# Split buffers handed over to weight prefetch, and four state-space chunks moved into the last group, in a hybrid SSD / sparse-attention block on eight cores

### What is the reference?

```python
h = rms_norm(x, g_norm_mix)
z, xbc, dt_raw, q, kv, att_g, mix_g = split(h @ w_in)
xs, bm, cm = split(silu(causal_dwconv(xbc)))              # 8 groups of the state-space branch
y = ssd_chunked(xs, dt, a, bm, cm) + d_skip * xs
y = rms_norm_by_group(y * silu(z), g_ssm_norm)
y_ssm = y @ w_ssm_branch                                  # 2048 x 1024
y_att = attention(q, kv, ...) @ w_attn_branch
x = x + (sigmoid(g_ssm) * y_ssm + sigmoid(g_att) * y_att) @ w_o
x = x + square(relu(rms_norm(x, g_norm_mlp) @ w_up)) @ w_down   # 1024 x 4096 and back
out = rms_norm(x, g_norm_final)
```

### What was edited?

The groups use two pairs of split buffers in place of three; the third pair becomes two more prefetch places, open from the groups on. A third new place is the one that held the transposed queries, open after the attention; `of`, which lay there, moves. So `MORE, MID, FREED` go from 1, 7, 14 to 3, 8, 12. The first four chunks of the state-space branch are loaded and multiplied inside the last group, two ahead of its third unit and two ahead of its fourth. The loads of `x_own` and `g_final`, which are read in the tail, are issued after the last group's output is gated, where they were issued in the fifth group.

```diff
 SSM_ORDER = [(0, 0), (0, 1), (0, 2), (0, 3), (1, 0), (1, 1), (1, 2), (1, 3),
              (0, 4), (0, 5), (0, 6), (1, 4), (1, 5), (0, 7), (1, 6), (1, 7)]
+SSM_EARLY = 4
...
-RING, MORE, MID, LATE, FREED = 14, 1, 7, 1, 14
+RING, MORE, MID, LATE, FREED = 14, 3, 8, 1, 12
...
+def slot(n):
+    return n % SPLITS if n < N_GRP else (n - N_GRP) % 2
+
+def split_before(n):
+    return n - SPLITS if n < N_GRP else n - 2 if n >= N_GRP + 2 else (N_GRP - SPLITS, N_GRP - SPLITS + 1)[n - N_GRP]
...
-        order += [i, i + 1, i + 2, i + 3] + att[:2] + [i + 4, i + 5, i + 6] + att[2:] + [i + 7]
-    order += [I_SSM[b][k] for b, k in SSM_ORDER]
+        ssm = [I_SSM[b][k] for b, k in SSM_ORDER[:SSM_EARLY]] if g == GROUPS - 1 else []
+        order += [i, i + 1, i + 2, i + 3] + att[:2] + ssm[:2] + [i + 4, i + 5, i + 6] + att[2:] + ssm[2:] + [i + 7]
+    order += [I_SSM[b][k] for b, k in SSM_ORDER[SSM_EARLY:]]
...
         if n == DONE[I_GRP] - 1:
-            queue = [RING + m for m in range(MORE)] + queue
+            queue = [RING] + queue
+        if n == DONE[I_GRP] + RING:
+            queue = [RING + m for m in range(1, MORE)] + queue
...
-        of = sb("of", [P, KT, OWN], offset=qn_at)
-        g_final = sb("g_final", [P, 512], offset=qr_at)
...
-        x_own = sb("x_own", [P, 512], offset=hid_at)
+        of = sb("of", [P, KT, OWN], offset=hid_at)
...
-        xn = sb("xn", [P, 512])
-        n_junk = sb("n_junk", [P, 512])
+        xn = n_junk = sb("xn", [P, 512])
+        x_own = sb("x_own", [P, 512])
...
+        g_final = sb("g_final", [P, 512], offset=h_at + 32 * D)
+
+        more_at = [seg_at, split_at + 4 * D * 2, split_at + 4 * D * 5]
+        more_at += [kv_at + 4 * D * n for n in range(5)] + [prob_at, prob_at + 4 * D, pcT_at]
...
-                    elif place >= RING:
+                    elif place > RING:
+                        sp.wait_ge(chunk_done, DONE[UNITS[N_GRP - 1]])
+                    elif place == RING:
                         sp.wait_ge(seg_summed, 2)
...
                 if n >= SPLITS:
-                    act.wait_ge(chunk_done, DONE[UNITS[n - SPLITS]])
+                    act.wait_ge(chunk_done, DONE[UNITS[split_before(n)]])
                 A(split(n)[0][:], where[:], ACT.Copy).then_inc(whi_ready, 1)
...
             for g in range(GROUPS):                          # ScalarE, and the same on VectorE
-                n = N_GRP + 4 * g + SPLITS
+                n = N_GRP + 4 * g + 2
...
-                if g == 4:
-                    for e in range(2):
-                        act.dma_start(x_own[...], ...).then_inc(late_loaded, 16)
-                        act.dma_start(g_final[...], ...).then_inc(late_loaded, 16)
             y_rms(1)
             xo_copy(GROUPS - 1)
             square_y(GROUPS - 1)
             y_rms(2)
+            act.wait_ge(y_done, GROUPS)
+            act.wait_ge(y_gated, GROUPS)
+            for e in range(2):
+                act.dma_start(x_own[...], ...).then_inc(late_loaded, 16)
+                act.dma_start(g_final[...], ...).then_inc(late_loaded, 16)
...
             def att_two(g, n):                               # TensorE
                 if 5 <= g < 7:
                     for b, k in ATT_ORDER[4 * (g - 5) + 2 * n:4 * (g - 5) + 2 * n + 2]:
                         att_chunk(b, k)
+                elif g == GROUPS - 1:
+                    ssm_chunks(2 * n, 2 * n + 2)
...
-            ssm_chunks(0, 2)
+            ssm_chunks(4, 6)
             y_sum(1)
-            ssm_chunks(2, 4)
             x_turn(GROUPS - 1, 0)
-            ssm_chunks(4, 5)
             x_turn(GROUPS - 1, 1)
-            ssm_chunks(5, 6)
             x_turn(GROUPS - 1, 2)
             y_turn(1)
             ssm_chunks(6, 7)
```

More of the change, by code:

```diff
@@ L267, in build @@
         ktok = sb("ktok", [P, NT, 2 * KVG * HD], offset=vtok_at)
-        qn_at = at[0]
         qT_n = sb("qT_n", [P, KVG * 2, OWN])
-        qr_at = at[0]
         qT_r = sb("qT_r", [P, KVG * 2, OWN])
-        of = sb("of", [P, KT, OWN], offset=qn_at)
-        g_final = sb("g_final", [P, 512], offset=qr_at)
         pos = sb("pos", [P, NT + 1], I32)
@@ L366, in build @@
         assert at[0] <= prob_at, at[0] - prob_at
-        more_at = [seg_at] + [kv_at + 4 * D * n for n in range(4)] + [prob_at, prob_at + 4 * D, pcT_at]
+        g_final = sb("g_final", [P, 512], offset=h_at + 32 * D)
+        more_at = [seg_at, split_at + 4 * D * 2, split_at + 4 * D * 5]
+        more_at += [kv_at + 4 * D * n for n in range(5)] + [prob_at, prob_at + 4 * D, pcT_at]
         more_at += [fall_at]
-        more_at += [split_at + 4 * D * n for n in range(2 * SPLITS)] + [h_at + 4 * D * n for n in range(8)]
+        more_at += [split_at + 4 * D * n for n in (0, 1, 3, 4)] + [h_at + 4 * D * n for n in range(8)]
         assert len(more_at) == MORE + MID + LATE + FREED
@@ L435, in split @@
         def split(n):
-            return whi[n % SPLITS], wlo[n % SPLITS]
+            return whi[slot(n)], wlo[slot(n)]
         def acc(p):
@@ L689, in _ @@
             high(22)
-            high(23)
             hid_half_tanh(1)
@@ L815, in _ @@
             y_rms(2)
+            act.wait_ge(y_done, GROUPS)
+            act.wait_ge(y_gated, GROUPS)
+            for e in range(2):
+                act.dma_start(x_own[e * OWN:(e + 1) * OWN, :].rearrange("p (q c) -> p q c", c=P),
+                              half_columns(a["x"][FIRST:S, :], e)).then_inc(late_loaded, 16)
+                act.dma_start(g_final[e * OWN:(e + 1) * OWN, :].rearrange("p (q c) -> p q c", c=P),
+                              half_columns(a["g_final"].to_broadcast([OWN, D]), e)).then_inc(late_loaded, 16)
             def mix_copy(half):
@@ L1054, in _ @@
             blk_low(1)
-            for n in range(18, 24):
+            for n in range(18, 23):
                 low(n)
@@ L1255, in mixed @@
                 dve.wait_ge(chunk_done, DONE[I_SSM[b][7]])
-                step(gated(b, bank[5 + b][:, 0:QTR], mix_part[:], 0))
+                step(gated(b, bank[6 - b][:, 0:QTR], mix_part[:], 0))
                 dve.wait_ge(att_read, b + 1)
@@ L1634, in att_chunk, with ssm_chunks @@
                 own_chunk(I_ATT[b][k], bank[4][:, QTR * b:QTR * b + QTR], of, 2 * k, k == 0, k == 3)
+            def ssm_chunks(first, last):
+                for b, k in SSM_ORDER[first:last]:
+                    if k == 0 and b == 1:
+                        pe.wait_ge(own_read, 1 + GROUPS)
+                    pe.wait_ge(yf_ready, 1 if k < 4 else 2 if k < 7 else 3)
+                    own_chunk(I_SSM[b][k], bank[6 - b][:, 0:QTR], yf[k // 4], 2 * (k % 4), k == 0, k == 7)
             def att_two(g, n):
```

### Where does the old version spend its time?

One profiled execution on the slowest core, in us unless ns is written; L12 is line 12 of the kernel. 1 busy time (PEld: TensorE's weight loads), 2 busy tenths in 40 slices (PEclk: granted clock), 3 DMA queues, 4 the chain that ended last, 5 costly groups with the idle time before them and its releaser, 6 DMA issues.

```text
span 500.9 us, 7441 instructions; the slowest of 8 cores (494.4 to 500.9 us)
## 1 busy us (share of the span) xinstructions
PE 469.6 (94%) x3018; PEld 342.8 (68%) x3018; DVE 250.0 (50%) x458; ACT 169.0 (34%) x302; POOL 11.6 (2%) x26
## 2 busy tenths in 40 slices
PE   7999899999989999999999999999998999997663
PEld 6777576889767777686777887777775655653331
DVE  1758861653585685685757757476664311110001
ACT  4845512456333444443534424332223001000001
POOL 0330000000000000000000000000000000000000
PEclk7999989999988999999999999999999999999999
DMA  7999325664252233260441699928464999999993
GB/s 220 263 325 333 118 85 209 211 209 148 105 168 85 85 135 118 86 214 38 169 169 46 190 329 267 323 107 245 176 208 137 301 345 337 319 331 345 338 303 123
DMA packets 30129, 103.48 MB, mean 207 GB/s; under 512 B 3392, under 2 KB 5216, under 8 KB 30096
## 3 DMA queue, kind: packets, MB, share of 16 engines
q1 hardware_dynamic: 28208, 101.45, 60.5%
q0 software_dynamic: 384, 0.85, 1.1%
q10 hardware_dynamic: 1504, 0.72, 0.7%
HBM read 102.74 MB, written 0.26 MB: 206 GB/s over the span
## 4 chain that ended last, share of the span: by engine, by line
PE 76%; DMA 13%; DVE 6%; ACT 2%; issue 2%; DVEq 0%; ACTq 0%
PE bank L1341 20%; PE bank L1367 16%; DMA raw<-in_weights 12%; PE bank L1344 9%; PE bank L1391 6%; PE bank L1396 3%; PE bank L1535 2%; PE bank L1423 2%; PE bank L1526 2%; PE bank L1591 2%; PE bank L1548 2%; PE bank L1407 2%; PE bank L1352 1%; PE bank L1571 1%; PE bank L1604 1%
## 5 line engine op out<-in xcount | busy, mean ns | idle before, releaser
L1341 PE MATMUL bank<-h_both,whi 128*128 128x512 f32 x464 | 115.7, 401 | 0.2 <-DVE h_both L868 0.2
L1341 PEld LDWEIGHTS bank<-h_both,whi 128*128 128x128 f32 x464 | 85.6, 190 | 22.8 <-issue 3.1
L856 DVE TENSOR_TENSOR wlo<-raw,whi 128x1024 fp32r<-128x1024 f32 x53 | 64.6, 1222 | 44.6 <-ACT whi L575 44.5
L1087 DVE SCALAR_TENSOR_TENSOR grp<-bank,vec,grp 128x511 f32<-128x511 f32 (+2 forms) x72 | 53.9, 748 | 48.3 <-ACT grp L703 46.6
L575 ACT ACTIVATE whi<-raw 128x1024 fp32r<-128x1024 f32 x53 | 55.6, 1055 | 41.0 <-PE bank L1396 37.6
L1344 PE MATMUL bank<-h_both,wlo 128*128 128x512 f32 x232 | 57.4, 389 | 0.0
L1344 PEld LDWEIGHTS bank<-h_both,wlo 128*128 128x128 f32 x232 | 43.6, 188 | 9.1
L1367 PE MATMUL bank<-raw,uf 128*64 128x256 f32 x256 | 34.2, 390 | 13.7 <-DMA raw<-in_weights 13.5
L703 ACT ACTIVATE grp<-bank,vec 128x512 f32<-128x512 f32 x24 | 18.7, 778 | 73.9 <-PE bank L1344 73.9
L1367 PE MATMUL bank<-raw,h_own 128*64 128x256 f32 x320 | 41.6, 389 | 0.0
L1367 PEld LDWEIGHTS bank<-raw,uf 128*64 128x64 f32 x256 | 16.4, 136 | 31.0 <-DMA raw<-in_weights 19.3
(11 more groups left out here) (259 smaller groups left out, 539.1 us busy)
## 6 DMA issues: line engine op xcount, KB each, us to landing
raw<-in_weights SPq DMA_DIRECT2D x189, 512.0 KB, 9.7
x_all<-in_x SPq DMA_DIRECT2D x4, 512.0 KB, 8.0
cst<-in_consts POOLq DMA_DIRECT2D x1, 342.0 KB, 9.8
mask<-in_consts POOLq DMA_DIRECT2D x1, 256.0 KB, 9.1
x_own<-in_x ACTq DMA_DIRECT2D x2, 128.0 KB, 7.2
g_final<-in_g_final ACTq DMA_DIRECT2D x2, 128.0 KB, 9.4
w<-in_w POOLq DMA_DIRECT2D x1, 192.0 KB, 11.6
out<-xn SPq DMA_DIRECT2D x1, 128.0 KB, 2.6
```

The lines of the kernel that those rows point to most:

```text
L856: V.tensor_tensor(w_lo[:], arrival(UNITS[n])[0][:], w_hi[:].bitcast(F32), ALU.subtract).then_inc(wlo_ready, 1)
L1087: ins = V.scalar_tensor_tensor(grp[:, j, back:S], acc(p)[:, 0:S - back], vec[:, tap:tap + 1], grp[:, j, back:S], ALU.mult, ALU.add)
L1341: T.matmul(acc(p)[:], w_hi[:, k * P:(k + 1) * P], part[:, k, :], start=(k == 0 and n == 0), stop=False)
```

### How fast was the old version?

| | before |
|---|---|
| median of 3 runs (lowest to highest) | 503.84 us (503.3 to 505.43) |
| the profiled execution: time, span of its slowest core | 503.01 us, 500.9 us |
| busy: TensorE, VectorE, ScalarE | 94%, 50%, 34% |
| moved by DMA, mean rate | 103.48 MB, 207 GB/s |
| chain that ended last: TensorE, DMA, VectorE | 76%, 13%, 6% |
| last unit of the last group ends | 381.9 us |

### What did the forecast say?

The prediction took the saturated weight stream after the last group to bound the kernel: seven chunks fewer, -11.2 us, later stream start +3.5, late loads +2.5, sum -5.2 us, so 498.7 us, range 496.0 to 502.8.

### What happened to the run time?

Change in run time: -1.1%.

The changed kernel took 498.56 us (median of 4 runs), the kernel before 504.63 us beside it; the ratio is 0.9893 with a 95% interval of 0.9874 to 0.9912, which is 5.4 us less (4.4 to 6.4). Each median holds one slow run (559.77 and 530.01 us), and the ratio leaves these out. The profiled execution took 498.07 us, the span of its slowest core, core 5, is 495.9 us, where it was 500.9 us.

What follows compares the result with a forecast made beforehand.

Steps and rivals of the forecast that it cites:

- The bound: Tail from 433.7 us: the end is set by loading weights, DMA engines full at 325 to 330 GB/s, 1.6 us a chunk.
- The places: Prefetch before the last group ends: three more places filled by then, three chunks fewer in the tail's stream, 4.8 us.
- The early chunks: Last group: four chunks used before its last unit save 6.4 us of stream, delay its start 3.5 us; 2.9 us gained.
- The bytes of the late loads: Tail: loads of x_own and g_final, 0.51 MB in small packets, move into the weight stream and add about 2.5 us.
- No wait for the split buffers: Groups: with two split pairs, about 8 us pass until the third unit, the tightest, so no wait was expected.
- The forecast's way to be wrong: Eight groups: shorter rotation leaves VectorE's half of one split open, 1.22 us each, 9.8 us, giving 508.4 us; slower overall 0.06.
- the hold of TensorE: Before the MLP: late loads may land late and hold TensorE, but over 10 us of slack against the stream covers it.

### Why was the prediction right, and where its steps were not?

The measured outcome, 5.4 us less (ratio 0.9893), has one main cause: the kernel's end was the end of one saturated stream of weights, which can't start until the last unit frees its buffers, and the change leaves seven chunks fewer for that stream. Three more places alone made the kernel 4.6 us faster (ratio 0.9908); with the four early chunks as well, and the loads of `x_own` and `g_final` left where they were, it was 8.3 us faster (0.9834). Those loads, moved into the stream, gave back some 3 us.

Point by point:

- **The bound.** The prediction took the end for the end of the loads. In the profile before, the chain from 433.72 to 493.63 us is waiting for weights, but for 1.2 us, and each of the runs that kept TensorE free of the late loads ends so too.
- **The places.** Three chunks at 1.6 us, 4.8 us, were forecast. They measured 4.6 us (3.0 to 6.2).
- **The early chunks.** Four chunks fewer in the stream, 6.4 us, less 3.5 us by which their work delays the last unit: 2.9 us. They measured 3.7 us, give or take 2 us; the last unit ends 4.2 us later with them (382.6 us against 378.4 us, mean of the cores). The 3.5 us came near by luck, since they were read off the wrong work. The row behind them, sixteen products in 3.44 us in the kernel before, is of two chunks and not four: the 32 chunks of `w_down` have 256 products, eight each. The granted clock was 0.55 from 386.5 to 390.05 us, where these two ran. In the last group of the change, at a granted clock of 1.00, two early chunks took 1.90 us (its timeline on core 5: start us, length us, engine line operation, tiles):

```profile
367.06 1.90 PE L1382 MATMUL bank<-raw,yf 128*64 128x256 f32 x16
...
372.84 1.90 PE L1382 MATMUL bank<-raw,yf 128*64 128x256 f32 x16
```

- **What the early chunks cost TensorE.** The prediction has no term for this. From 387 to 404 us TensorE is busy 12.4 to 16.0 us in the three kernels with early chunks, at a granted clock of 0.70 to 0.82; in the three without, 16.8 us or more at 0.92 to 1.00. It begins to transpose the mixed branches, ahead of `w_o`, at 405.0 to 405.4 us with them and at 400.2 to 401.2 us without (means of the cores). The stream hid this, but it came out of TensorE's slack.
- **The bytes of the late loads.** 2.5 us were forecast, from the share of the span that their queue had. Loaded a second time in the tail, with TensorE not waiting for them, they cost 2.3 us (give or take 1.6 us), and moved alone in the kernel before 2.1 us (1.3 to 2.9).
- **No wait for the split buffers.** TensorE waited for none. The mean end of the last unit with the places alone, 378.4 us, is no later than before, 379.4 us. The forecast's way to be wrong, VectorE's half of a split left open in each group, did not come about.
- **The step that failed: the hold of TensorE.** The prediction said that the late loads may hold TensorE before the MLP, and put that at nothing, since TensorE has over 10 us of slack against the stream. That holds for the kernel before, where it waited for weights in the tail (us in total, times, longest us):

```profile
PE bank L1367 <- DMA raw<-in_weights: 13.5, 26, 1.5
```

In the change the residual waits for all four loads, the last of which landed at 424.5 us on the slowest core, and TensorE waited 6.6 to 9.6 us over the cores. With the lower clock behind the wait the hold was larger: from its first transposition of the mixed branches to its first of the up projection's output TensorE took 25.6 to 28.9 us over the cores, and 16.1 us in the kernel before and in each kernel that doesn't wait for these loads in the tail. So the hold was 9.5 to 12.8 us, 10.6 us on the mean. The slack had become smaller, since the same change had shortened the stream: with the same bytes in the stream and no wait for them, TensorE took 61.1 to 65.7 us from there to its last product, for work that took 54.3 us without a break on core 5 of the change, so the slack was 6.8 to 11.4 us, 8.8 us on the mean. So the hold used it up. In the change TensorE waits for weights 1.4 us or less on every core, and on core 5, the slowest, it was busy without a break to 489.72 us, while the DMA engines were 12% busy from 486 us on.
- **What that step cost.** Little, and not settled. By the ratios the change took 0.7 us more than the kernel with the same bytes and no wait for them, give or take 1.4 us; in their profiles TensorE's last product ends 2.2 us later on the mean of the cores (486.9 us against 484.7 us). It offset the early chunks' larger gain. The terms -4.8, -2.9 and 2.5 us measured -4.6, -3.7 and 3.0 us, each with an error of 1.5 to 2 us, so that the sum, -5.2 us, came out so close is in part luck.

The wait also lowered TensorE's clock. After the 9.6 us in which it stood, the granted clock was 0.59 from 424.5 to 434 us, so most of that stretch ran at the lower of the two levels, 1.2 GHz, and 24 matmuls that take 2.74 us at full clock before the change took 4.51 us. From 434 us it was 1.00, that is 2.4 GHz. The Trainium skill, "TensorE: Matmul & The Clock Gate", section "HAM oscillation — how this bites in real kernels", says that a wait for a load can let the clock fall, so that the work behind the wait starts slow; this trace agrees, with those 1.77 us on 24 matmuls. The line of the chain before (start us, length us, what):

```profile
415.73 2.74 PE bank L1367 x24
```

### What carries over to other kernels?

Where a tail is bound by loading, count the chunks that remain when the last buffers open: each place that is open earlier is worth one chunk's time at the stream's rate (here three were worth 4.6 us), a chunk used earlier is worth that less the delay of its own work, and a small load moved into the tail costs its own share. Work out the slack of the compute engine for the stream as it will be after the change, and set against it the whole hold, the slower work behind the wait included. A wait that cost nothing behind a long stream (8.3 us in the kernel before) can reach the end once the stream is shorter.

### What was not expected of the hardware?

A small load is slow to land for its size where many weights are on their way. The 128 KB loads of `x_own` and `g_final`, in the changed kernel's table of DMA issues (out<-in engine op xcount, KB each, median us to landing):

```profile
x_own<-in_x ACTq DMA_DIRECT2D x2, 128.0 KB, 13.3
g_final<-in_g_final ACTq DMA_DIRECT2D x2, 128.0 KB, 17.0
```

In the kernel before they took 7.2 and 9.4 us, in the fifth group. The DMA engines were 96% busy there too (295 to 312 us), so a full stretch alone does not tell how late a small load lands; but the weight chunks, 512 KB each, landed after 7.8 us there (median), and after 21.9 us from 400 to 426 us in the change. In the change the longest of the small loads took 20.6 us from issue to landing, about as long as a weight chunk, although they went by ScalarE's queue. The Trainium skill, "DMA: Bandwidth & Descriptors", section "Queues, rings and completion order", says that each DMA engine goes in turn through the queues that have work, a packet at a time. That fits with a late small load that gets a share of the engines, and not with one that waits for the weights ahead of it, and this trace agrees: the first load of `x_own`, issued at 401.5 us, landed after 10.8 us, at 412.3 us, while the five weight chunks issued from 392.7 to 400.3 us took 20.5 us or more each, so that none of them had landed before 413.2 us.
